# A decoder layer on eight cores: gr gated in two steps, mask and first-norm transposes placed elsewhere, the last block's sums in R

## The edit

VectorE's second product for gr becomes an item of its own, `gr2`, which stands after the copy of gv. The mask's transposes (`mt`) stand after the first pair of gr and gv groups, not ahead of it. Load, statistics, scaling and transposes of the next block's first norm stand one tick sooner. The last block's residual sums go into R, not into x1, and its first sum no longer waits for the stores of the block before.

```diff
@@ front
-        if here and T >= 2:
-            self.take(("mt", n), "A")
-            add(("mt", n))
         if here:
             for i in range(4):
                 self.group("gr", n, i, sr)
                 self.group("gv", n, i, sv)
+                add(("gr2", n, i))
+                if i == 0 and T >= 2:
+                    self.take(("mt", n), "A")
+                    add(("mt", n))
@@ ticks
-                if t == 44:
+                if t == 43:
                     for tt in range(NT):
                         add(("xl", n + 1, tt))
-                if t in (45, 47, 49, 51):
-                    add(("st", n + 1, 0, (t - 45) // 2))
-                if t == 51:
+                if t in (44, 46, 48, 50):
+                    add(("st", n + 1, 0, (t - 44) // 2))
+                if t == 50:
                     add(("rs", n + 1, 0))
-                if t in (52, 54, 56, 58):
-                    add(("xs", n + 1, 0, (t - 52) // 2))
-                if t in (60, 62):
-                    self.tp(n + 1, 0, (t - 60) // 2, [0, 1, 2, 3])
+                if t in (51, 53, 55, 57):
+                    add(("xs", n + 1, 0, (t - 51) // 2))
+                if t in (59, 61):
+                    self.tp(n + 1, 0, (t - 59) // 2, [0, 1, 2, 3])
@@ build_nc; st, fin, so, op and e2 use xsum(g) where they used x1
+    def xsum(m):
+        return x1 if m < nb - 1 else R
@@ VectorE, op
                     if ch == 0:
                         e.wait_ge(x_in[tt], x_res_count(g))
-                        if g:
+                        if g and g < nb - 1:
                             e.wait_ge(x_out[tt], 16 * g)
@@ VectorE, gr
                     e.tensor_tensor(out=t3[:, tt, :], in0=ps[k][:, :], in1=gout_bc[:], op=ALU.mult).then_inc(free[k], 1)
-                    e.wait_ge(sig_s, 3 * n + 3)
+                elif kind == "gr2":
+                    _, g, tt = it
+                    e.wait_ge(sig_s, 3 * (4 * g + tt) + 3)
                     freed(e, ("gr", g, tt))
                     e.tensor_tensor(out=t3[:, tt, :], in0=t3[:, tt, :], in1=sig[:], op=ALU.mult).then_inc(t3_s, 1)
```

More of the change, by code:

```diff
@@ L683, in _ @@
                     e.wait_ge(fin_done, 4 * g + tt + 1)
-                    e.dma_start(out=out_d.ap()[b, T * TB + tt * 128:T * TB + (tt + 1) * 128, :], in_=x1[:, tt, :]).then_inc(x_out[tt], 16)
+                    e.dma_start(out=out_d.ap()[b, T * TB + tt * 128:T * TB + (tt + 1) * 128, :], in_=xsum(g)[:, tt, :]).then_inc(x_out[tt], 16)
             for tt in range(NT):
@@ L988, in _ @@
                     _, g, w, tt = it
-                    src = R if w == 0 else x1
+                    src = R if w == 0 else xsum(g)
                     junk = xs[w % 2][:, tt, :] if w < 2 else xs[1][:, tt, :]
@@ L1247, in _ @@
                     e.wait_ge(rs_s[2], 2 * g + 2)
-                    e.scalar_tensor_tensor(out=x1[:, tt, :], in0=x1[:, tt, :], scalar=rstd[2][:, tt:tt + 1], in1=gfin_bc[:],
+                    e.scalar_tensor_tensor(out=xsum(g)[:, tt, :], in0=xsum(g)[:, tt, :], scalar=rstd[2][:, tt:tt + 1], in1=gfin_bc[:],
                                            op0=ALU.mult, op1=ALU.mult).then_inc(fin_done, 1)
@@ L1320, in _ @@
                         e.wait_ge(x_in[tt], x_res_count(g))
-                        if g:
+                        if g and g < nb - 1:
                             e.wait_ge(x_out[tt], 16 * g)
-                    e.tensor_tensor(out=x1[:, tt, ch * 512:(ch + 1) * 512], in0=R[:, tt, ch * 512:(ch + 1) * 512], in1=rp[:], op=ALU.add).then_inc(x1_done, 1)
+                    e.tensor_tensor(out=xsum(g)[:, tt, ch * 512:(ch + 1) * 512], in0=R[:, tt, ch * 512:(ch + 1) * 512], in1=rp[:], op=ALU.add).then_inc(x1_done, 1)
                 elif kind == "gr":
@@ L1437, in _ @@
                     freed(e, ("f2", g, ch, tt))
-                    e.tensor_tensor(out=x1[:, tt, ch * 512:(ch + 1) * 512], in0=x1[:, tt, ch * 512:(ch + 1) * 512], in1=rp[:], op=ALU.add).then_inc(x2_done, 1)
+                    e.tensor_tensor(out=xsum(g)[:, tt, ch * 512:(ch + 1) * 512], in0=xsum(g)[:, tt, ch * 512:(ch + 1) * 512], in1=rp[:], op=ALU.add).then_inc(x2_done, 1)
     return nc
```

## The computation

```python
h = modulate(rmsnorm(x, g_mix), shift_a, scale_a)          # first norm
gq, gk, gv, gr, gg, mq, mk, mv = split(h @ w_in)
log_a = log_sigmoid(gg @ w_gla_gate + b_gla_gate) / 16
o_gla = rmsnorm(gla(gq, gk, gv, log_a), g_gla_out) * silu(gr)  # chunked linear attention
o_moba = moba(mq, mk, mv, rel_bias)   # softmax over own 256-key block + 3 chosen blocks
x = x + gate_a * (concat(o_gla, o_moba) @ w_out)
h = modulate(rmsnorm(x, g_mlp), shift_m, scale_m)          # second norm
x = x + gate_m * (square(relu(h @ w_ff1)) @ w_ff2)
return rmsnorm(x, g_final)
# x: (32, 2048, 1024) f32; w_ff1: 1024 x 4096
```

## The kernel as it stood

| | before |
|---|---|
| median of 3 runs | 4109.47 us |
| lowest, highest | 4107.61, 4603.77 us |
| the profiled execution's time | 4112.26 us |
| its span (slowest core) | 4110.5 us |
| TensorE busy (PE) | 3684.3 us, 90% |
| VectorE busy (DVE) | 1992.1 us, 48% |
| ScalarE busy (ACT) | 1942.2 us, 47% |
| mean granted TensorE clock, by core | 0.955 to 0.958 |
| chain that ended last | PE 70%, DVE 10%, DMA 6%, issue 6%, ACT 5% |

### One profiled run, no edit

One profiled execution on the slowest core, in us unless ns is written; L12 is line 12 of the kernel. 1 busy time (PEld: TensorE's weight loads), 2 busy tenths in 40 slices (PEclk: granted clock), 3 DMA queues, 4 the chain that ended last, 5 costly groups with the idle time before them and its releaser, 6 DMA issues.

```text
span 4110.5 us, 64777 instructions; the slowest of 8 cores (4089.8 to 4110.5 us)
## 1 busy us (share of the span) xinstructions
PE 3684.3 (90%) x18766; PEld 1582.9 (39%) x19126; DVE 1992.1 (48%) x4132; ACT 1942.2 (47%) x3910; POOL 29.5 (1%) x48
## 2 busy tenths in 40 slices
PE   5675798998989898999989898998999999998988
PEld 2222343343344444443344444443344444443333
DVE  1322546364365546354365646445365646445342
ACT  1322444646544454646544454645644454645631
POOL 1000000000000000000000000000000000000000
PEclk7787999999999999999999999999999999999989
DMA  9599744342344545352354445253344544344244
GB/s 183 134 180 170 142 144 144 124 144 93 113 155 154 155 134 155 114 155 92 103 161 149 152 135 164 93 166 102 103 154 148 160 134 155 103 140 124 86 133 133
DMA packets 486894, 563.50 MB, mean 137 GB/s; under 512 B 29231, under 2 KB 448383, under 8 KB 486564
## 3 DMA queue, kind: packets, MB, share of 16 engines
q1 hardware_dynamic: 458052, 533.30, 41.9%
q0 software_dynamic: 28512, 26.04, 5.7%
HBM read 548.63 MB, written 61.90 MB: 149 GB/s over the span
## 4 chain that ended last, share of the span: by engine, by line
PE 70%; DVE 10%; DMA 6%; issue 6%; ACT 5%; SPq 1%; DVEq 1%; ACTq 0%
PE ps L793 28%; PE ps L829 19%; PE ps L954 7%; PE ps L933 4%; PE ps L800 3%; DMA s_wslot<-wb_in 2%; PE ps L942 2%; DVE s_rp L1317 2%; DMA s_arena<-w_ada 1%; PE ps L753 1%; PE ps L819 1%; DVE s_x L1323 1%; DMA s_wslot<-wb_out 1%; ACT s_Pt L1142 1%; DVE s_arena L1346 1%
## 5 line engine op out<-in xcount | busy, mean ns | idle before, releaser
L793 PE MATMUL ps<-s_hT,s_wslot 128*128 128x512 bf16 x5477 | 1300.0, 385 | 90.2 <-DMA s_wslot<-wb_in 35.8
L1142 ACT ACTIVATE s_Pt<-ps,s_nbias 128x512 bf16<-128x512 f32 (+3 forms) x1280 | 728.6, 621 | 592.9 <-PE ps L933 297.4
L829 PE MATMUL ps<-s_wslot,s_arena 128*128 128x512 bf16 x4013 | 922.1, 379 | 4.4
L793 PEld LDWEIGHTS ps<-s_hT,s_wslot 128*128 128x128 bf16 x5632 | 542.5, 99 | 717.0 <-issue 135.8
L829 PEld LDWEIGHTS ps<-s_wslot,s_arena 128*128 128x128 bf16 x4096 | 397.9, 98 | 458.7 <-issue 0.2
L1426 DVE TENSOR_TENSOR s_arena<-s_arena 128x512 bf16<-128x512 bf16 x512 | 217.6, 425 | 727.5 <-ACT s_arena L1156 726.1
L1156 ACT ACTIVATE s_arena<-ps 128x512 bf16<-128x512 f32 x512 | 304.6, 595 | 430.5 <-PE ps L793 430.0
L800 PE MATMUL ps<-s_wslot,s_hT 128*128 128x512 bf16 x1508 | 350.8, 390 | 34.1 <-DMA s_wslot<-wb_in 32.1
L954 PE MATMUL ps<-s_Pt,s_Vint 128*128 128x512 bf16 (+3 forms) x1217 | 333.2, 350 | 24.1 <-issue 10.7
L819 PE MATMUL ps<-s_wslot,s_attnT 128*128 128x512 bf16 x993 | 234.8, 388 | 57.2 <-DMA s_wslot<-wb_out 37.9
L1404 DVE TENSOR_TENSOR s_Pt<-s_Pt,s_Mown 128x256 bf16<-128x256 bf16 (+1 forms) x512 | 127.2, 255 | 326.9 <-ACT s_Pt L1142 312.7
(11 more groups left out here) (161 smaller groups left out, 3049.1 us busy)
## 6 DMA issues: line engine op xcount, KB each, us to landing
s_wslot<-wb SPq DMA_DIRECT2D x256, 1024.0 KB, 5.5
s_wslot<-wb_in SPq DMA_DIRECT2D x96, 1024.0 KB, 5.4
s_R<-x SPq DMA_DIRECT2D x128, 512.0 KB, 8.3
s_wslot<-wb_out SPq DMA_DIRECT2D x32, 1024.0 KB, 9.4
out<-s_x SPq DMA_DIRECT2D x64, 512.0 KB, 10.9
s_arena<-w_ada SPq DMA_DIRECT2D x8, 2048.0 KB, 19.2
wb<-w_ff POOLq DMA_DIRECT2D x16, 1024.0 KB, 56.3
s_x<-w_ada SPq DMA_DIRECT2D x4, 2048.0 KB, 22.0
```

The costliest lines, as they stand in the source:

```text
L793: mm = e.matmul(ps[k][:, :], lhsT=wv(sl)[:, kc, c0:c0 + 128], rhs=hT[w][:, kc, :], start=(kc == 0), stop=(kc == 7))
L829: mm = e.matmul(ps[k][:, :], lhsT=uT[:, fc, tt * 128:(tt + 1) * 128], rhs=wv(sl)[:, fl, :], start=(fc == 0), stop=(fc == 31), skip_group_c ...
L1142: e.activation(out=Pt[:, (2 * st + par) % NPT, lo:TB], in_=ps[k][:, lo:TB], func=AF.Exp, bias=nbias[:, h:h + 1], scale=1.0).then_inc(free[ ...
```

## On the chip

The edit saved 1.2% of the run time.

| | before | after |
|---|---|---|
| runs of one session | 4107.61, 4108.78, 4109.47, 4144.47 us | 4063.88, 4066.64, 4066.81, 4069.19, 4070.68 us |
| ratio, 95% interval | | 0.9878 (0.9833 to 0.9923) |
| median of these runs | 4109.1 us | 4066.8 us (4068.0 us with the run left out) |
| slowest core's span in the trace | 4110.5 us | 4067.2 us |

Runs in which the cores of one die were slowed as a whole are left out of the table and the ratio. The medians differ by about 42 us, where 38 us were forecast; the ratio stands for 50 us, because 4144.47 us is among the runs before. Each core's own span fell by 23 to 68 us, and by 38 to 41 us on five of the eight.

The account below looks back on a forecast made before the run. The prediction took TensorE, busy for 90% of the span, to bound the kernel. From 4109.5 us it took 27 us for the first norm and 11 us for the gating: 4071 us, range 4050 to 4097.

Parts of the forecast that it names:

- the first norm: End of a block's ticks: one more f2 group covers TensorE's wait for ScalarE's evictions, 29.7 us less about 3; gain 27 us.
- the gating: Second norm's transposes: last gv copy no longer behind a waiting gr product, loop starts later; 0.7 us net per block, 11 us.
- the mask: Mask transposes: TensorE's 13.3 us wait vanishes there, but TensorE then runs sooner into the wait for VectorE; gain nothing.
- the last block: First residual sum freed from block 14's stores, but TensorE waits 11.59 us there for wb_out weights; gain nothing.
- Its discount: First norm, blocks that end a sequence: last scaled input on VectorE too late for the sooner transposes; about 3 us off.
- The strongest way to a slower kernel: Ahead of second norm's transposes: lower clock 3 us longer per block, late product 0.7 us; about 4145 us; slower by over 2%: 0.03.

## Review

### Why the prediction was right

The kernel became 42 us faster (4067 us against 4109), and 38 us had been forecast: 27 for the first norm, 11 for the gating, nothing for the mask and the last block. The first two made the gain, and each shows by itself. That the sum comes so near is in part luck: over 13 of the 16 blocks on one core the first norm gave 22.5 us, less than forecast, the gating 14.3, more than forecast, and the mask 2 to 5, so the misses offset each other. Of the 40.1 us by which that core's span fell, 39.3 lie in these blocks.

**The main cause: the first norm's transposes one tick sooner.** It was said that TensorE's wait for ScalarE to evict these transposes, 24.9 us ahead of K and 4.8 us between the halves, would be covered by one more group of f2 matmuls (1.7 us), for 27 us in all. The wait between the halves is gone, and the wait ahead of K fell from 24.9 to 5.8 us; that remainder had been counted as gain. Over 13 blocks on one core the stretch from the first qk product to the next block's K became 22.5 us shorter (2256.7 to 2234.2), 1.7 us per block. With the transposes alone moved, the kernel took 0.9946 (0.9929 to 0.9963) of the time before, 22 us less; with load, statistics and scaling moved too, 0.9959 (0.9941 to 0.9977), 17 us less. The intervals overlap, and the stretch was the same 2234.2 us in both; so load, statistics and scaling add nothing that can be seen. Nor is the time given back: with only this norm's items moved, the next block's stretches that hold TensorE's waits for VectorE summed to 457.2 and 105.4 us in 13 blocks, against 457.0 and 106.8 before.

**Its discount.** The 3 us taken off for the blocks that end a sequence, where the sooner transposes would wait for the last scaling, were right in size: the three of them among these 13 gained 0.8 to 1.1 us each, where the others gained 1.6 to 2.0 and one of them 3.8, which no run explains. TensorE's wait for the scaled input came three times more than before, 6.3 us against 4.3 in all.

**The gating in two steps: right mechanism, too small a term.** The forecast was 0.7 us per block, 11 us in all: the last copy of gv no longer stands behind a product that waits for ScalarE (1.2 us won), but the loop between the engines begins later by a 0.68 us copy. These two leave 0.52 us, not 0.7; and both were mis-sized. Measured from the first gr product to the second half of the second norm's transposes, it is 11.21 us before and 10.17 us after: 1.04 us per block. The first block that has a second norm is not counted: TensorE waits there for weights between these groups, 8.89 us before and 8.85 with this part alone. With this part alone the kernel took 0.9962 (0.995 to 0.9974) of the time before, 16 us less. With the first product put back ahead of the copy, and all else changed, the stretch is 9.77 us. So the copies' new place is worth 1.44 us (11.21 to 9.77), not 1.2, and the copy ahead of the first product costs 0.40 us (9.77 to 10.17), not 0.68. The copy costs less than its length because of two dependent products on VectorE the second starts 0.79 us after the first (3483.01 to 3483.80, with `sig` ready before both), with the copy between them 1.20 us after (3224.20 to 3225.40): it fills part of a gap that was there. The Trainium skill (VectorE: DVE Perf Modes, The DRAIN you can't avoid) says that a semaphore after each of a chain of copies costs nothing extra. The trace agrees for products and copies that signal but do not wait for each other: they start 0.60 us apart, less than the 0.68 us that each lasts. A product that waits for the one directly ahead of it is another case, and starts 0.79 us after it.

**The mask.** It was said that TensorE's 13.3 us there would come back as a later wait. They did, as 22.4 us at the gr and gv groups. With the mask alone moved, TensorE's waits for VectorE at the mask, at gr and gv and at the norm's transposes summed to 97.0 us on one core, against 97.8 before; the single run took 4110.54 us, no change. "Nothing" was wrong by a little: one stretch, from the block's bias (a short VectorE operation ahead of the last gr and gv pair) to its first qk product, became 2 to 5 us shorter over 13 blocks, which is put down to TensorE's clock below.

**The last block's sums in R.** Nothing was forecast, since TensorE waits there for weights and not for the sum. The trace agrees: before the first sum VectorE idles 0.17 us instead of 0.24, and TensorE still waits for weights, 9.04 us on one core (10.03 before). From the last block's sum over K to the end that core took 416.2 us before and 418.1 after, 414.5 to 416.2 us in the four runs that leave this part out, and 413.1 in the other run that has it, so no gain shows. The part was not run by itself.

**The strongest way to a slower kernel** was that the idle time gathered ahead of the second norm's transposes would keep TensorE at its lower clock some 3 us longer per block, and the late first product cost 0.7 us. About 4145 us were given for it; over 15 blocks these two terms alone make 55 us, which would be 4165. It did not come: the stretch from bias to qk took 8.62 us at worst in 13 blocks of one core before, and 7.78 after. Counted from the last copy of gv, which now starts sooner, it is 6.23 us at worst in both, so the part at the lower clock grew no longer.

On one core the parts add up. Over the 13 blocks, each part moved alone, 22.5 us for the first norm, 14.3 us for the gating and 2 to 5 us for the mask make 39 to 42 us; the whole change measured 39.3 (3060.3 to 3021.0).

### What to carry to other kernels

Where every engine walks one list, an item that frees another engine's buffer should not stand behind one that waits for a third engine: putting the copy of gv ahead of the product that waits for ScalarE gave 1.04 us per block. A round trip, such as transposes and their evictions, can be hidden by putting one more independent group (1.7 us here) between its start and its reader; loading and scaling its inputs sooner as well did not matter here. A wait that vanishes (13.3 us at the mask) is no gain until the wait behind it is seen not to grow.

### What was not expected of the hardware

TensorE's granted clock changes what a wait costs here, and a part that only shifts idle time can win or lose by it. Stretches of 4 us in the kernel after, core 0: three of one block, then four of another (start and end, length, busy us of PE, PEld, DVE, ACT, POOL, granted clock, DMA share, GB/s).

```profile
3226.00:3230.00 4.00, 1.48 (x7) 0.49 (x5) 2.12 (x5) 2.59 (x5) 0.00 (x0) 1.00 0.73 231
3230.00:3234.00 4.00, 1.05 (x16) 0.91 (x16) 3.23 (x7) 2.77 (x5) 0.00 (x0) 0.84 0.91 292
3234.00:3238.00 4.00, 3.63 (x21) 2.43 (x22) 3.79 (x6) 2.99 (x5) 0.00 (x0) 0.50 0.01 2
...
3442.00:3446.00 4.00, 1.66 (x9) 0.68 (x6) 3.00 (x5) 2.93 (x8) 0.00 (x0) 1.00 0.00 0
3446.00:3450.00 4.00, 3.41 (x11) 1.37 (x12) 2.98 (x6) 1.86 (x3) 0.00 (x0) 0.72 0.00 0
3450.00:3454.00 4.00, 2.94 (x22) 1.46 (x20) 2.59 (x5) 2.23 (x4) 0.00 (x0) 0.86 0.90 285
3454.00:3458.00 4.00, 2.17 (x22) 1.51 (x23) 3.62 (x7) 3.82 (x7) 0.00 (x0) 1.00 0.75 243
```

In the first block TensorE works 1.48 and 1.05 us of two stretches, and the granted clock is then 0.50, the 1.2 GHz level, just where the transposes and the first qk group run: 7.77 us from bias to qk. In the second block, the third of its sequence (T = 2), idle time stands ahead of the last pair of gr and gv groups, the clock is low there (0.72), and back at 1.00 (2.4 GHz) for the transposes: 5.87 us. The Trainium skill (TensorE: Matmul & The Clock Gate, Part 1: The HAM clock gate) says that the gate follows how busy the engine has been lately. The trace agrees: 0.50 after the two stretches with 1.48 and 1.05 us of work, 1.00 after two with 3.41 and 2.94. With the mask in its old place none of the 13 blocks of core 0 had the full clock throughout from 2 to 5 us after its bias; with the mask alone moved one had it, with the whole change three. That this is what shortens the stretch by 2 to 5 us is a reading of these rows; no run set the clock by itself.
